# Channel squares of four more norms added up on GpSimd, with one TensorE sum each, in a decoder trunk on eight cores

## What was changed

F2, F3, Z0 and Z1 join the norms whose squares GpSimd adds up in float32. F2's sum stands ahead of `square_u(0)` in GpSimd's program, F3's behind `square_u(1)`, Z0's and Z1's behind `square_u(13)` and `square_u(14)`. TensorE has one matmul with ones for each of them instead of eight: for F2 behind the second ff1 group of chunk 1, for F3 behind the sixth of chunk 2, for Z0 and Z1 behind the second ff2 group of chunks 13 and 14. ScalarE no longer squares for Z0 and Z1. The float32 buffers of the Z sums are two others, which the mixer used.

```diff
--- before.py
+++ after.py
@@ -22,7 +22,7 @@
 NORMS = (["P0", "P1", "P2", "P3", "M", "m0", "m1", "m2", "m3"] + [f"X{a}" for a in range(4)]
          + [f"F{a}" for a in range(4)] + [f"Z{a}" for a in range(4)])
 NI = {n: i for i, n in enumerate(NORMS)}
-SUMMED = ("X1", "X2", "X3", "F0", "F1")
+SUMMED = ("X1", "X2", "X3", "F0", "F1", "F2", "F3", "Z0", "Z1")
 GAIN = {"P": G_MIX, "M": G_MEM, "m": G_MIX, "X": G_X, "F": G_FFN, "Z": G_FIN}
 
 XT = [1, 2, 3, 0]
@@ -346,7 +346,7 @@
                 if kc == 0 and nb_before(n):
                     need_hT(nb_before(n))
                 if n[0] == "Z":
-                    pe.wait_ge(s_sqz, 8 * int(n[1]) + kc + 1)
+                    pe.wait_ge(s_sqz, kc + 1)
                 elif n == "P0":
                     pe.wait_ge(s_sq0d if kc % 2 else s_sq0a, kc // 2 + 1)
                 elif n == "P1" and kc % 2:
@@ -357,7 +357,8 @@
 
             def sums_one(n):
 
-                need_hT(nb_before(n))
+                if nb_before(n):
+                    need_hT(nb_before(n))
                 pe.wait_ge(s_sq, sq_n(n, 7))
                 pe.matmul(bank[nb(n)], ones[:], sq[0], start=True, stop=True).then_inc(s_sum, 8)
 
@@ -779,14 +780,13 @@
                 if c < 15:
                     for fc in range(8):
                         ff1(c + 1, fc, "F")
-                        if c < 2:
-                            sums(f"F{c + 2}", fc)
+                        if c < 2 and fc == 4 * c + 1:
+                            sums_one(f"F{c + 2}")
                 if c < 15:
                     for dc in range(8):
                         ff2(c, dc)
-                        if c > 12 and dc < 4:
-                            sums(f"Z{c - 13}", 2 * dc)
-                            sums(f"Z{c - 13}", 2 * dc + 1)
+                        if c > 12 and dc == 1:
+                            sums_one(f"Z{c - 13}")
 
 
             def ff2_half(half, d2):
@@ -805,7 +805,7 @@
             def sums_half(half, d2):
                 if d2 == 0:
                     need_hT(("Z1", "Z2")[half])
-                pe.wait_ge(s_sqz, 24 + 4 * half + d2 + 1)
+                pe.wait_ge(s_sqz, 8 + 4 * half + d2 + 1)
                 for j in range(2):
                     ins = pe.matmul(bank[6 + half][:, 0:256], ones[:],
                                     sq[d2 % 2][:, 256 * j:256 * j + 256], start=(d2 == 0 and j == 0),
@@ -1184,8 +1184,9 @@
                         relu(c + 1, fc)
                 if c < 2:
                     rs(f"F{c + 2}")
+                if c == 15:
+                    final_squares(2)
                 if c > 12:
-                    final_squares(c - 13)
                     rs(f"Z{c - 13}")
             for half in range(2):
                 lo, hi = 256 * half, 256 * half + 256
@@ -1679,7 +1680,7 @@
 
             def squares_sum(n, src, ready):
 
-                acc, sqf = Lb[:, 0], Lb[:, 1]
+                acc, sqf = (view(86.5, 2048), view(88.5, 2048)) if n[0] == "Z" else (Lb[:, 0], Lb[:, 1])
 
                 def step(out, a, b, op):
                     if acc_steps[0]:
@@ -1822,6 +1823,11 @@
             def after_att(a):
                 def ready(kc):
                     p.wait_ge(s_res, res_x(a, kc))
+                return ready
+
+            def after_ffn(a):
+                def ready(kc):
+                    p.wait_ge(s_res, res_f(12 + a, kc))
                 return ready
 
             def xa(a):
@@ -1885,14 +1891,17 @@
                     r = rtmp[i % 3]
                     p.tensor_tensor(uT[c % 2][:, fc, :], r, r, ALU.mult).then_inc(s_u, 1)
 
+            squares_sum("F2", xa(2), after_att(2))
             square_u(0)
             wait_full(("X4", 3, 7))
             for i in (7, 8, 9):
                 load_ff(i)
             for c in range(15):
-                if c < 2:
-                    squares(f"F{c + 2}", xa(c + 2), after_att(c + 2))
                 square_u(c + 1)
+                if c == 0:
+                    squares_sum("F3", xa(3), after_att(3))
+                if c in (12, 13):
+                    squares_sum(f"Z{c - 12}", xa(c - 12), after_ffn(c - 12))
                 if c == 3:
                     wait_full(("ff1", 3, 7))
                     wait_full(("ff2", 3, 7))
```

## What the kernel has to compute

```python
def rmsnorm(x, g):
    y = x * rsqrt(mean(x * x, axis=-1, keepdims=True) + EPS)
    return y * g

# x: (4, 4096, 1024) float32
hq = rmsnorm(x, norm_x_g)                    # X norms
...
x = x + einsum('bshe,hed->bsd', att, w_xo)
hf = rmsnorm(x, norm_ffn_g)                  # F norms
u = square(relu(einsum('bsd,df->bsf', hf, w_ff1)))   # d_ff = 4096
x = x + einsum('bsf,fd->bsd', u, w_ff2)
return rmsnorm(x, final_norm_g)              # Z norms
```

## Baseline

| what | us or share |
|---|---|
| median of 3 runs | 1053.41 (1051.56 to 1055.47) |
| span of the profiled execution, slowest core | 1053.3 |
| spans of its 8 cores | 1046.3 to 1053.3 |
| TensorE (PE) busy | 960.1, 91% |
| VectorE (DVE) busy | 450.5, 43% |
| GpSimd (POOL) busy | 456.8, 43% |
| ScalarE (ACT) busy | 388.9, 37% |
| share of PE in the chain that ended last | 79% |
| line 356, `sums`, PE, 120 matmuls | 41.3 busy; 21.5 idle before them |
| line 1676, `squares`, POOL, 84 squares | 89.9 busy, mean 1.096 |
| line 1688, `squares_sum`, POOL: squares; adds | mean 1.039; mean 1.267 |
| line 1168, `relu`, ACT, 128 of 128x512 | 76.4 busy, mean 0.597 |
| TensorE's granted clock, mean of core 6 | 0.968 of full speed |

### Its profile

How to read it: one execution, slowest core, us unless ns; L and a number is a source line. 1 busy time by engine, 2 the same in 40 slices (tenths; PEclk the granted TensorE clock), 3 DMA queues, 4 the chain that set the end, 5 groups by cost and what they waited for, 6 DMA issues and landing times.

```text
span 1053.3 us, 17597 instructions; the slowest of 8 cores (1046.3 to 1053.3 us)
## 1 busy us (share of the span) xinstructions
PE 960.1 (91%) x4837; PEld 455.6 (43%) x4837; DVE 450.5 (43%) x720; ACT 388.9 (37%) x748; POOL 456.8 (43%) x462
## 2 busy tenths in 40 slices
PE   3788787899899897699999999999999999999995
PEld 1244543444454443344444444444444444444453
DVE  3667529334836729565543333111111111112345
ACT  2657334346436354465664211111111111111342
POOL 1636148166274573848842454333333333323210
PEclk9899898989989999799999999999999999999998
DMA  8999830391130032007006640008101300000224
GB/s 188 236 213 208 146 61 1 120 179 33 62 100 2 5 133 64 2 1 160 2 1 94 112 77 1 2 1 137 24 1 21 61 1 1 1 1 1 81 81 160
DMA packets 17318, 72.94 MB, mean 69 GB/s; under 512 B 2640, under 2 KB 4816, under 8 KB 13136
## 3 DMA queue, kind: packets, MB, share of 16 engines
q0 software_dynamic: 5184, 32.70, 18.7%
q1 hardware_dynamic: 12048, 39.13, 11.9%
HBM read 89.85 MB, written 14.68 MB: 99 GB/s over the span
## 4 chain that ended last, share of the span: by engine, by line
PE 79%; DVE 9%; issue 4%; ACT 4%; DMA 2%; DVEq 0%; POOL 0%; SPq 0%; ACTq 0%; POOLq 0%
PE psum L367 31%; PE psum L749 20%; PE psum L686 6%; PE psum L704 5%; PE psum L606 3%; PE psum L356 2%; PE psum L528 2%; DVE sb_scr L1214 2%; PE psum L801 2%; PE psum L479 2%; DVE sb_scr L1392 2%; PE psum L421 1%; PE psum L382 1%; DVE sb_scr L1245 1%; DMA sb_xt<-xp 1%
## 5 line engine op out<-in xcount | busy, mean ns | idle before, releaser
L367 PE MATMUL psum<-sb_scr,sb_wreg 128*128 128x512 bf16 x1264 | 295.4, 387 | 10.0 <-ACT sb_scr L1015 3.5
L1382 DVE TENSOR_TENSOR sb_xt<-sb_xt,psum 128x512 f32<-128x512 f32 x184 | 124.1, 685 | 314.3 <-PE psum L749 284.4
L1886 POOL TENSOR_TENSOR sb_scr<-sb_scr 128x512 bf16<-128x512 f32 x128 | 132.5, 1039 | 253.1 <-ACT sb_scr L1168 253.1
L1168 ACT ACTIVATE sb_scr<-psum 128x512 f32<-128x512 f32 x128 | 76.4, 597 | 346.8 <-PE psum L367 325.7
L367 PEld LDWEIGHTS psum<-sb_scr,sb_wreg 128*128 128x128 bf16 x1264 | 123.9, 99 | 164.7 <-issue 26.8
L749 PE MATMUL psum<-sb_scr,sb_wreg 128*128 128x512 bf16 x736 | 162.6, 379 | 0.2
L1676 POOL TENSOR_TENSOR sb_scr<-sb_xt 128x512 bf16<-128x512 f32 (+1 forms) x84 | 89.9, 1096 | 54.8 <-PE psum L356 43.1
L1214 DVE SCALAR_TENSOR_TENSOR sb_scr<-sb_xt,sb_gains,psum 128x512 bf16<-128x512 f32 x128 | 87.0, 742 | 60.2 <-ACT psum L840 60.2
L749 PEld LDWEIGHTS psum<-sb_scr,sb_wreg 128*128 128x128 bf16 x736 | 72.0, 98 | 87.3 <-issue 1.7
L686 PE MATMUL psum<-sb_wreg,sb_scr 128*128 128x512 bf16 x256 | 62.7, 399 | 6.7 <-DVE sb_scr L1214 6.3
L382 PE MATMUL psum<-sb_wreg,sb_scr 128*128 128x512 bf16 x256 | 58.2, 379 | 4.2 <-ACT sb_scr L868 4.2
(11 more groups left out here) (155 smaller groups left out, 1122.4 us busy)
## 6 DMA issues: line engine op xcount, KB each, us to landing
sb_wreg<-w_ff POOLq DMA_DIRECT2D x12, 1024.0 KB, 14.1
sb_xt<-xp SPq DMA_DIRECT2D x16, 512.0 KB, 9.1
sb_xt<-x SPq DMA_DIRECT2D x16, 512.0 KB, 15.4
y<-sb_xt SPq DMA_DIRECT2D x16, 512.0 KB, 3.0
sb_scr<-w_ff POOLq DMA_DIRECT2D x4, 1024.0 KB, 20.8
sb_wreg<-w_in POOLq DMA_DIRECT2D x3, 1024.0 KB, 30.4
sb_wreg<-w_in POOLq DMA_DIRECT2D x4, 512.0 KB, 9.2
sb_wreg<-w_xk POOLq DMA_DIRECT2D x2, 1024.0 KB, 18.5
```

What stands on the lines that cost most here:

```text
L367: ins = pe.matmul(bank[b], w[:, kc, c0:c0 + 128], src[:, kc, :], start=(kc == 0), stop=(kc == 7))
L1168: a.activation(out=rtmp[i % 3], in_=bank[b], func=AF.Relu).then_inc(s_relu, 1)
L1382: v.tensor_tensor(x[:, dc, :], x[:, dc, :], bank[b], ALU.add).then_inc(s_res, 1)
L1886: p.tensor_tensor(uT[c % 2][:, fc, :], r, r, ALU.mult).then_inc(s_u, 1)
```

## Expected

TensorE was taken to bound the feed-forward part; -6.4 us for matmuls, -1.7 for the old wait and +3.3 for the new one sum to -4.8 us, so 1048.6 us, range 1044 to 1054.

## On the chip

Change in run time: -0.43%.

The change made the kernel 0.43% faster: a median of 1049.61 us against 1055.59 us for the kernel before in the same session (10 runs each), a ratio of 0.9957 with a 95% interval of 0.9942 to 0.9971, or 3.1 to 6.1 us.

The account below looks back on a forecast made before the run.

Parts of the forecast that it names:

- 28 fewer matmuls on TensorE: Four norms, F2, F3, Z0 and Z1: seven of eight sums dropped in each, 6.4 us gained, all on the path.
- an old wait of 1.70 us: Third ffn norm: TensorE's wait for GpSimd's first square goes, since that square is made far earlier; 1.70 us gained.
- a new wait of 3.3 us: Last attention output: F2's sum delays relus, the second ffn norm and the residual that frees a bank; 3.3 us lost.
- One sum: Stage with the first final norm: one matmul with ones costs about 0.23 us of TensorE's time.
- the strongest way to a slower time: Behind the new gap TensorE's granted clock falls, costing about 8 us, ending near 1057 us; any slower result given 0.08.
- the three later sums on GpSimd: Sums of F3, Z0 and Z1 have a whole stage each; no TensorE wait expected from them.

## Afterwards

### Why the prediction was right, and what it left out

The prediction was a gain of 4.8 us, 0.46%, from three terms: 28 fewer matmuls on TensorE (6.4 us), an old wait of 1.70 us that goes, and a new wait of 3.3 us because the sum of the third ffn norm (F2) on GpSimd delays the relus. Measured was 0.43% (ratio 0.9957, interval 0.9942 to 0.9971). The mechanism is the one that was told, but the gains were put 1.2 us too small and the loss 1.6 us too small. That these errors nearly cancel, and the total fits so closely, is luck.

**The main cause of the gain is TensorE's own time for the sums.** From the first ff2 of the MLP on, 21 matmuls fewer gave 5.8 us on the median core (440.34 to 434.52). With eight matmuls in place of each single one, and all else as changed, 4.50 of these came back, and the kernel took 1058.98 us, a ratio of 1.0027 to the kernel before. One sum was priced at 0.23 us; measured were 0.214 to 0.216, so 28 are 6.0 us, not 6.4. The 0.23 set the busy time of 32 matmuls (7.07 us) against a stage read by its starts; by starts it would have been 0.25, which also holds the short hold of the first pair. The remaining 1.3 us of this stretch were in no term: some 0.5 us lie in the stages of the first two final norms, where a square of ScalarE seems to have held the sums, 0.5 in the first two ff2 stages and 0.2 in the stage of the third final norm. What held TensorE in the last two places was not pursued.

**The old wait went, as forecast.** Where the third ffn norm was put back to eight sums, TensorE waited 1.69 us for GpSimd's first square again. With the gap described next removed, and the four norms as changed, the stretch from the last attention transposes to the first ff2 took 43.52 us against 47.03 before: 3.5 us gained there, where seven matmuls and the wait had been put at 3.3.

**The new wait came where and as long as forecast.** GpSimd needed 19.3 us for F2's sum; the fourth relu waited 11.63 us; the Ln and Exp of the second ffn norm, next in ScalarE's program, followed only then, and VectorE's norm and residual after it. TensorE stood idle for 3.2 us on every core and went on 3.4 us later by its starts, against a forecast of 3.3. The Trainium skill, page "TensorE: Matmul & The Clock Gate", section "Architectural detail: the array is 16× 32×32, not 1× 128×128", says that ScalarE and VectorE take their instructions strictly in order. The trace agrees: an Ln whose sum had been finished for about 14.5 us (the matmul with ones started at 571.27, the Ln at 586.19) stood behind a waiting relu. With that Ln and Exp moved ahead of the fourth relu, nothing else changed, the kernel took 1045.45 us, a ratio of 0.9899, and the wait was gone, though the relu waited nearly as long (10.44 us).

**What failed is the price of that wait.** The prediction took the gap at its length. Behind it the granted clock stood at 0.64 on average from 594 to 602 us on core 4, a mix of the levels 1.2 and 2.4 GHz, and 24 matmuls took 8.06 us instead of 5.18. Against the 43.52 us without the gap and the 3.4 us by which TensorE went on later, the stretch was 1.3 to 2.9 us longer, 1.6 on the median core: so the gap cost 4.9 us (48.45 less 43.52), not 3.3. A fall of the clock behind the gap had been named as the strongest way to a slower time, with 8 us taken from a slice elsewhere in the trace; it did happen, on all eight cores, at about a sixth to a third of that size. The Trainium skill, page "TensorE: Matmul & The Clock Gate", section "HAM oscillation — how this bites in real kernels", says that an array that waits long enough for its data begins its next work at the lower rate. The trace agrees for this gap of 3.2 us, and the 1.70 us wait of the kernel before left the clock at 1.00.

**The account.** Gains of 3.5 and 5.8 us, where 8.1 in all were forecast, less 4.9, where 3.3 were forecast, leave 4.4 us by the medians of the two stretches, and the times say 4.5 (0.0043 of 1055.59). Of the 5.8 us, the stages of F3, Z0 and Z1 gave 1.5, 1.8 and 1.8; each of the first two ff2 stages took 13.82 us instead of 14.06, and the stage of the third final norm was 0.2 us shorter.

**Left out of the risks, rightly:** the three later sums on GpSimd cost no wait on TensorE. They delay relus too (2.79 us for F3, 3.89 and 4.54 for Z0 and Z1), but the squared relus of a chunk are wanted a whole stage later.

### What to carry to other kernels

Before work is moved onto an engine with idle time, follow what waits behind it in every in-order program: here 19 us on an idle GpSimd held a relu that could wait, and with it a norm that could not, which moving one pair of ScalarE instructions ahead of that relu repaired (a ratio to the kernel before of 0.9899 in place of 0.9957). Price a new gap on TensorE with the matmuls behind it too: look at the granted clock there, not only at the wait. And where cores reach a stage at times 7 us apart, compare stretches on each core; a gain of 4 us is then seen to a few tenths.

### What the runs showed of the hardware

A wait of 3.2 us on TensorE, after some 28 us of dense matmuls, was followed by a lowered granted clock on each of the eight cores (a mean of 0.50 to 0.64 in the first 2 us behind it, where 0.50 is 1.2 GHz), at a cost behind the wait that ran from 1.3 to 2.9 us between cores of one execution; a wait of 1.7 us at nearly the same place was not, as the clock stood at 1.00 there. GpSimd's float32 steps of 128x512 took 1.04 us for a square and 1.27 us for an add in this MLP as in the attention, with TensorE busy throughout and VectorE's norm running beside part of them (614.69 to 620.05 us). The Trainium skill, page "GPSIMD Engine Reference", section "3.1 Elementwise — side-by-side cycle accounting", gives about 2.6 cycles per element for two inputs, an estimate of 1.11 us at its 1.2 GHz, and the measured durations lie on either side of it.
